# Modulation and first norm of a two-layer backbone in one stage

## The chip, the cores and the metric

One core of one Trainium2 chip. The metric is the device time of one execution in microseconds, the median of several runs.

## The reference

The kernel computes two layers (a bidirectional SSD mixer, a differential attention, each followed by a PEER expert mixer) for 512 latent and 256 context tokens of width 1024, in float32. What the change touches is the modulation of layer 0 and its first norm:

```python
def rmsnorm(x, g):
    xf = x.astype(jnp.float32)
    y = xf * lax.rsqrt(jnp.mean(xf * xf, axis=-1, keepdims=True) + EPS)
    return (y * g.astype(jnp.float32)).astype(x.dtype)

def modulate(x, g, shift, scale):
    return rmsnorm(x, g) * (1.0 + scale) + shift

def ada_mod(cvec, w, b):
    m = jax.nn.silu(cvec) @ w + b
    return jnp.split(m[..., None, :], 6, axis=-1)
...
        sh1, sc1, g1, sh2, sc2, g2 = ada_mod(c, ada_w[i], ada_b[i])
        csh1, csc1, cg1, csh2, csc2, cg2 = ada_mod(c_ctx, ada_w[i], ada_b[i])
        h = modulate(x, norm_mix_g[i], sh1, sc1)
        hc = modulate(ctx, norm_mix_g[i], csh1, csc1)
```

## The kernel before

The kernel is a row of stages, with a barrier of all engines and freed semaphores between them. The first stage makes the first 4 of 24 blocks of modulation vectors (each from 2 MB of weights: 64 small matmuls on TensorE and 8 for the bias, a copy by VectorE, two stores to device memory); those four blocks hold the shift and scale of the first norm. The second stage loads six tiles of 128 rows, the gain and the shift and scale (broadcast to all 128 partitions), takes the mean of squares on ScalarE, scales and shifts on VectorE, and turns each tile on TensorE into `hT`, the input of the projections that follow. The other 20 blocks are made in the projection stage. All loads and stores of these stages are issued by SyncE on one queue, in the order of the program.

Of the kernel before, what the change touches and what calls it, by code (L numbers as in the profile page):

```python
# [13 lines left out]
ALU = mybir.AluOpType  # L14
ACT = mybir.ActivationFunctionType
# [4 lines left out]
P = 128  # L20
D = 1024
KD = D // P
LAT, CTX = 4, 2
NT = LAT + CTX
T = NT * P
TL = LAT * P
EPS = 1e-6
BANK = 512
# [15 lines left out]
def bcast(ap, shape):  # L44
    return ap.broadcast_to(shape)
# [36 lines left out]
def sbuf(ctx, nc):  # L82

    def allocate(name, shape, dt=F32):
        return ctx.enter_context(nc.sbuf_tensor(f"{name}_{nc.next_id()}", shape, dt))
    return allocate
# [5 lines left out]
def load_modulation_weights(k, sp, g, w, slot, free, value, w_in, b, b_in):  # L92

    if value:
        sp.wait_ge(free, value)
    sp.dma_start(w[:, slot, :], k.ins["ada_w"][g]).then_inc(w_in, 16)
    sp.dma_start(b[:, slot, :], k.ins["ada_b"][:, g * BANK:(g + 1) * BANK]).then_inc(b_in, 16)


def modulate_on_pe(k, bank, w, b, slot, full):  # L100

    nc = k.nc
    for kt in range(KD + 1):
        for j in range(4):
            out = k.ps[32 * j:32 * j + 32, bank, 0:P]
            if kt < KD:
                at = kt * BANK + j * P
                mm = nc.tensor.matmul(out, k.cs[:, kt, :], w[:, slot, at:at + P], start=kt == 0, stop=False)
            else:
                mm = nc.tensor.matmul(out, k.ones[0:1, 0:32], b[:, slot, j * P:(j + 1) * P], start=False, stop=True)  # L110
    mm.then_inc(full, 1)


def store_modulation(k, sp, g, m, slot, ready, value, done):

    sp.wait_ge(ready, value)
    layer, at = g // 12, g % 12 * BANK
    for r in range(2):
        sp.dma_start(k.mods[layer, r, at:at + BANK].rearrange("(j c) -> j c", j=4), m[16 * r:P:32, slot, :]).then_inc(done, 16)


def modulation_stage(k):

    nc, ins = k.nc, k.ins
    RING = ADA_FIRST
    with ExitStack() as ctx:
        sb = sbuf(ctx, nc)
        c = sb("ada_c", [P, KD, 2])
        w = sb("ada_w", [P, RING, KD * BANK])
        b = sb("ada_b", [1, RING, BANK])  # L130
        m = sb("ada_m", [P, RING, P])
        c_in, silu, const_in = k.sem("c_in"), k.sem("silu"), k.sem("const_in")
        w_in = [k.sem(f"ada_w_in{s}") for s in range(RING)]
        b_in = [k.sem(f"ada_b_in{s}") for s in range(RING)]
        ps_full, m_ready, done = k.sem("ada_ps_full"), k.sem("ada_m_ready"), k.sem("ada_done")
        block = ctx.enter_context(nc.Block())

        @block.sync
        def _(sp):
            sp.dma_start(c[:], ins["c_cols"]).then_inc(c_in, 16)  # L140
            for g in range(RING):
                load_modulation_weights(k, sp, g, w, g, None, 0, w_in[g], b, b_in[g])
                if g == 0:
                    sp.dma_start(k.ones[:], ins["ones"]).then_inc(const_in, 16)
            sp.dma_start(k.ident[:], ins["ident"]).then_inc(const_in, 16)
            sp.dma_start(k.tri[:], ins["tri"]).then_inc(const_in, 16)
            for g in range(RING):
                store_modulation(k, sp, g, m, g, m_ready, g + 1, done)
            sp.wait_ge(const_in, 48)
            sp.wait_ge(done, 32 * RING)  # L150

        @block.scalar
        def _(act):
            act.wait_ge(c_in, 16)
            for r in range(2):
                last = nc.scalar.activation(k.cs[:, :, 16 * r:16 * r + 16], bcast(c[:, :, r:r + 1], [P, KD, 16]), ACT.Silu)
            last.then_inc(silu, 1)

        @block.tensor
        def _(pe):  # L160
            pe.wait_ge(silu, 1)
            pe.wait_ge(const_in, 48)
            for g in range(RING):
                pe.wait_ge(w_in[g], 16)
                pe.wait_ge(b_in[g], 16)
                modulate_on_pe(k, g, w, b, g, ps_full)

        @block.vector
        def _(dve):
            for g in range(RING):  # L170
                dve.wait_ge(ps_full, g + 1)
                nc.vector.tensor_copy(m[:, g, :], k.ps[:, g, 0:P]).then_inc(m_ready, 1)


def norm_stage(k, src, layer, gain, shift_at, scale_at, tiles, hT, keep_h, ahead=()):
# [301 lines left out]
def ssd_scan_stage(k, xb, bct, dt, y):  # L477
# [5 lines left out]
    with ExitStack() as ctx:  # L483
# [37 lines left out]
        def _(act):  # L521
# [23 lines left out]
            for n in range(NB - 1):  # L545
                build(n)
# [4 lines left out]
            for n in range(2 * NG):  # L551
                if n + NB - 1 < 2 * NG:
                    build(n + NB - 1)
                exp_seg(n)
# [1150 lines left out]
def build(nc, ins, out, debug=False):  # L1705
    with ExitStack() as top:
        k = Core(nc, top, ins, debug)
        sb = sbuf(top, nc)
        ident, tri, ones = sb("ident", [P, P]), sb("tri", [P, 2, P]), sb("ones", [P, P])
        k.ident, k.tri, k.ones = ident, tri, ones  # L1710
        k.cs = sb("ada_silu", [P, KD, 32])
        modulation_stage(k)
        k.end_stage()
        x1, x2, x3 = k.xs
        with ExitStack() as ctx:
            wide = sbuf(ctx, nc)("y", [P, NT, DI])

            flat = wide[:].rearrange("p t c -> p (t c)")
            hT = flat[:, 0:KD * T].rearrange("p (k c) -> p k c", k=KD)
            w = flat[:, KD * T:KD * T + 4 * KD * P].rearrange("p (s c) -> p s c", s=4)  # L1720
            norm_stage(k, ins["x_all"], 0, ins["norm_mix_g"][0], 0, 1, NT, hT, False)
            k.end_stage()
            with ExitStack() as scan:
                s2 = sbuf(scan, nc)
                xb, bct, dt = s2("xb", [P, NT, DI + MB * P]), s2("bct", [P, 2 * MB, T]), s2("dt", [P, NT, DH])
                ssd_project_stage(k, hT, w, xb, bct, dt)
                k.end_stage()
                ssd_scan_stage(k, xb, bct, dt, wide)
                k.end_stage()
            ssd_output_stage(k, wide, ins["x_all"], x1)  # L1730
            k.end_stage()
        for layer in range(2):
            tiles = NT if layer == 0 else LAT
            src, dst = (x1, x2) if layer == 0 else (x3, out)
            if layer == 1:
                with ExitStack() as ctx:
                    s2 = sbuf(ctx, nc)
                    o, qT, kT, v = s2("o", [P, LAT, D]), s2("qT", [P, AH, TL]), s2("kT", [P, AH, T]), s2("v", [P, NT, D])
                    with ExitStack() as c2:
                        hT = sbuf(c2, nc)("hT_a", [P, KD, T])  # L1740
                        norm_stage(k, x2, 1, ins["norm_mix_g"][1], 0, 1, NT, hT, False)
                        k.end_stage()
                        attention_project_stage(k, hT, qT, kT, v)
                        k.end_stage()
                    attend_stage(k, qT, kT, v, o)
                    k.end_stage()
                    attention_output_stage(k, o, x2, x3)
                    k.end_stage()
            peer_stage(k, layer, tiles, src, dst, layer == 1)
            k.end_stage()  # L1750
# [64 lines left out]
```

## Time and profile before

| | |
|---|---|
| median of 3 runs | 4961.5 us (4953.31 to 4964.98) |
| profiled execution, its own time | 4953.23 us |
| its span | 4951.5 us |
| mean granted clock of TensorE | 0.961 |
| busy: PE, DVE, ACT, POOL | 86%, 57%, 38%, 32% |
| DMA | 305 GB/s over the span |

The span is cut into 40 slices of 124 us; a digit is the busy share of a slice in tenths. The two stages of the change end at 73 us and lie within the first slice:

```profile
## 2 busy tenths in 40 slices
PE   5999899978888888888888886999868888888887
PEld 3665366433433334333343332446533333333332
DVE  2331298236666666666666664206456666666665
ACT  1110265014444444444444443105234444444443
```

### The profile page before, as it was taken

Reading aid. Unit: us, or ns where it says so; the run is one execution under the profiler, and the core shown is the slowest. Engines: PE = TensorE matmul, PEld = TensorE weight load, DVE = VectorE, ACT = ScalarE, POOL = GpSimd, SP = SyncE. Lnnn points to the kernel's source line nnn. Section 1 sums busy time; section 2 is a strip of 40 time slices with the busy share of each in tenths; the row PEclk is TensorE's granted clock in tenths of the full one; section 3 lists DMA queues with packets and bytes.
Section 4 is the critical chain, followed back from the end, with each engine's and each line's share of the span. In section 5 each row is a group of like instructions: output and inputs, shape, how many; then the busy total and the mean of one; then the engine's idle time right before and its main releaser. Section 6 shows DMA issues by size and latency. Waiting matters only on the chain. (4 is left out here: it accounts for less than half of the span.)

```text
span 4951.5 us, 44233 instructions
## 1 busy us (share of the span) xinstructions
PE 4247.2 (86%) x13470; PEld 2075.0 (42%) x13470; DVE 2835.5 (57%) x6696; ACT 1873.2 (38%) x5308; POOL 1596.3 (32%) x1414
## 2 busy tenths in 40 slices
PE   5999899978888888888888886999868888888887
PEld 3665366433433334333343332446533333333332
DVE  2331298236666666666666664206456666666665
ACT  1110265014444444444444443105234444444443
POOL 0000175004444444444444442000034444444443
PEclk8999899989999999999999998999989999999999
DMA  4542000449999999999999997200199999999998
GB/s 192 192 175 100 24 1 1 161 167 420 420 420 419 418 419 414 415 409 419 417 411 419 416 414 319 79 28 2 68 378 419 420 420 418 415 413 418 414 415 349
DMA packets 218686, 1515.00 MB, mean 306 GB/s; under 512 B 25464, under 2 KB 26424, under 8 KB 47824
## 3 DMA queue, kind: packets, MB, share of 16 engines
q0 software_dynamic: 184320, 1342.26, 65.7%
q1 hardware_dynamic: 34128, 169.91, 8.9%
q8 instruction: 108, 1.77, 0.1%
q14 instruction: 130, 1.06, 0.1%
HBM read 1495.20 MB, written 16.88 MB: 305 GB/s over the span
## 5 line engine op out<-in xcount | busy, mean ns | idle before, releaser
L1069 PE MATMUL ps<-pe_ring,pe_diag 128*128 128x512 f32 x5120 | 2489.2, 623 | 489.2 <-ACT pe_diag L1137 481.3
L1024 POOL DMA_INDIRECT pe_ring<-in_peer_uv,pe_ids x1280 | 1388.7, 1085 | 2677.2 <-PE ps L1069 1744.1
L1279 DVE CUSTOM_DVE_ANT_0 pe_ring<-pe_ring,pe_h 128x1024 f32<-128x1024 f32 x1280 | 1568.5, 1225 | 1077.8 <-DMA pe_ring<-in_peer_uv,pe_ids 1077.7
L1069 PEld LDWEIGHTS ps<-pe_ring,pe_diag 128*128 128x128 f32 x5120 | 926.1, 194 | 1898.0 <-ACT pe_diag L1137 1077.0
L1129 ACT ACTIVATE pe_act<-pe_dot 128x1 f32<-128x1 f32 x1280 | 259.5, 203 | 1708.1 <-DVE pe_dot L1279 1706.2
L1137 ACT ACTIVATE pe_diag<-ident,pe_weight 128x128 f32<-128x128 f32 x1280 | 513.8, 401 | 41.9
L1133 ACT ACTIVATE pe_weight<-pe_act,pe_gates 128x1 f32<-128x1 f32 x1280 | 377.3, 295 | 46.6 <-ACT pe_act L1129 0.4
L1039 PE MATMUL ps<-pe_wq,pe_hT 128*128 128x256 f32 x1280 | 293.2, 383 | 1.6 <-ACT pe_hT L1154 1.6
L1039 PEld LDWEIGHTS ps<-pe_wq,pe_hT 128*128 128x128 f32 x1280 | 245.3, 192 | 67.8 <-issue 37.7
L371 PE MATMUL ps<-y 128*128 128x512 f32 (+1 forms) x768 | 256.1, 492 | 6.9 <-DMA y<-in_w_xbc 6.9
L371 PEld LDWEIGHTS ps<-y 128*128 128x128 f32 x768 | 145.6, 192 | 113.2 <-issue 97.0
L911 PE MATMUL ps<-so_w,so_yT 128*128 128x512 f32 x384 | 166.5, 594 | 0.0
L397 PE MATMUL ps<-ip_wz,y 128*128 128x512 f32 x384 | 165.0, 592 | 0.0
L590 POOL TENSOR_TENSOR sc_w<-sc_w,sc_cbm 128x512 f32<-128x512 f32 x96 | 130.5, 1370 | 66.1 <-ACT sc_w L542 66.1
L1425 PE MATMUL ps<-hT_a,ap_w 128*128 128x512 f32 x256 | 123.7, 602 | 6.8 <-DMA ap_rot<-in_rot 6.8
L473 POOL COPY bct<-ip_st 128x512 f32<-128x512 f32 x8 | 4.9, 615 | 385.6 <-ACT ip_st L421 385.6
L452 DVE TENSOR_SCALAR ip_acc<-ip_pad,ip_cw,ip_cb 128x772 f32<-128x772 f32 x24 | 16.4, 683 | 193.3 <-ACT ip_pad L410 193.3
L534 ACT ACTIVATE sc_dtri<-tri,sc_dta 128x128 f32<-128x128 f32 x384 | 121.3, 390 | 11.5 <-DVE sc_dta L696 11.5
L409 ACT ACTIVATE ip_pad<-ps 128x512 f32<-128x512 f32 x24 | 14.4, 598 | 266.5 <-PE ps L371 266.5
L397 PEld LDWEIGHTS ps<-ip_wz,y 128*128 128x128 f32 x384 | 72.9, 190 | 91.4 <-issue 91.4
L911 PEld LDWEIGHTS ps<-so_w,so_yT 128*128 128x128 f32 x384 | 73.0, 191 | 90.0 <-issue 90.0
L572 POOL TENSOR_TENSOR sc_xdt<-xb,dt 128x2048 f32<-128x2048 f32 x12 | 43.4, 3617 | 196.4 <-DVE sc_wend L707 196.4
(211 smaller groups left out, 3754.3 us busy)
## 6 DMA issues: line engine op xcount, KB each, us to landing
ip_wz<-in_ada_w SPq DMA_DIRECT2D x20, 2048.0 KB, 8.1
pe_ring<-in_peer_uv,pe_ids POOLq DMA_INDIRECT x1280, 15.4
pe_wq<-in_peer_q_w SPq DMA_DIRECT2D x16, 1024.0 KB, 18.8
y<-in_w_xbc SPq DMA_DIRECT2D x24, 512.0 KB, 5.0
ada_w<-in_ada_w SPq DMA_DIRECT2D x4, 2048.0 KB, 13.6
ip_wz<-in_w_z SPq DMA_DIRECT2D x4, 2048.0 KB, 7.8
so_w<-in_ssd_out_w SPq DMA_DIRECT2D x4, 2048.0 KB, 18.5
ap_w<-in_w_qk SPq DMA_DIRECT2D x16, 512.0 KB, 3.4
```

The costliest lines, as they stand in the source:

```text
L371: mm = nc.tensor.matmul(k.flat[:, s * 2 * BANK + o:s * 2 * BANK + o + n], w[:, m % RW, kt * P:(kt + 1) * P], hT[:, kt, a:a + n], start=kt ...
L397: mm = nc.tensor.matmul(k.ps[:, 2 + i % 2, :], hT[:, kt, t * P:(t + 1) * P], wz[:, n % 2, kt * BANK:(kt + 1) * BANK], start=kt == 0, stop= ...
L590: nc.gpsimd.tensor_tensor(w[:, n % WS, :].rearrange("p (r e) -> p r e", r=4), w[:, n % WS, :].rearrange("p (r e) -> p r e", r=4), bcast(cb ...
L911: mm = nc.tensor.matmul(k.ps[:, b + n, :], yT[:, t % 2, m, :], w[:, m, n * BANK:(n + 1) * BANK], start=m == 0, stop=m == MX - 1)
L1024: pool.indirect_dma_start(out=ring[:, n % SLOTS, :], out_offset=None, in_=ins[f"peer_uv{layer}"], in_offset=bass.IndirectOffsetOnAxis(ap=i ...
L1039: mm = nc.tensor.matmul(k.ps[:, 0, 0:2 * P], hT[:, t % 2, kt, :], wq[:, at:at + 2 * P], start=kt == 0, stop=kt == KD - 1)
L1069: mm = nc.tensor.matmul(k.ps[:, 3 + 2 * (t % 2) + b, :], diag[:, n % NDIAG, :], ring[:, n % SLOTS, D + b * BANK:D + (b + 1) * BANK], start ...
L1129: nc.scalar.activation(act_out[:, s, e:e + 1], dot[:, s, e:e + 1], ACT.Gelu).then_inc(gelued, 1)
L1133: nc.scalar.activation(weight[:, s, e:e + 1], act_out[:, s, e:e + 1], ACT.Copy, scale=gates[:, s, e:e + 1]).then_inc(weighted, 1)
L1137: nc.scalar.activation(diag[:, n % NDIAG, :], k.ident[:], ACT.Copy, scale=weight[:, s, e:e + 1]).then_inc(diag_ready, 1)
L1279: V.tensor_tensor_reduce(out=ring[:, n % SLOTS, 0:D], in0=ring[:, n % SLOTS, 0:D], in1=h[:, t % 2, :], scale=1.0, scalar=0.0, op0=ALU.mult ...
L1425: mm = nc.tensor.matmul(k.ps[:, 2 * (m % 2), :], w[:, m % RW, kt * P:(kt + 1) * P], hT[:, kt, 0:TL], start=kt == 0, stop=kt == KD - 1)
```

## The change

The modulation stage and the first norm become one stage, `opening_stage`. TensorE waits for `ones` and `ident`, loaded behind the first weight block, and no longer for `tri`. Gain and rows are loaded behind the weights, and then the modulation vectors are stored and loaded back. ScalarE takes the squares of all six tiles, VectorE one mean and one reciprocal for all, with one root between them. Drains on VectorE are semaphore waits. The transposes use banks 4 to 7. `norm_stage` stays for the later norms; the helpers `load_modulation_weights`, `modulate_on_pe` and `store_modulation` are unchanged.

```diff
-def modulation_stage(k):
+def opening_stage(k, hT):
...
         @block.sync
         def _(sp):
             sp.dma_start(c[:], ins["c_cols"]).then_inc(c_in, 16)
-            for g in range(RING):
-                load_modulation_weights(k, sp, g, w, g, None, 0, w_in[g], b, b_in[g])
-                if g == 0:
+            for n in range(RING):
+                load_modulation_weights(k, sp, n, w, n, None, 0, w_in[n], b, b_in[n])
+                if n == 0:
                     sp.dma_start(k.ones[:], ins["ones"]).then_inc(const_in, 16)
-            sp.dma_start(k.ident[:], ins["ident"]).then_inc(const_in, 16)
-            sp.dma_start(k.tri[:], ins["tri"]).then_inc(const_in, 16)
-            for g in range(RING):
-                store_modulation(k, sp, g, m, g, m_ready, g + 1, done)
-            sp.wait_ge(const_in, 48)
+                    sp.dma_start(k.ident[:], ins["ident"]).then_inc(const_in, 16)
+            sp.dma_start(g[:], ins["norm_mix_g"][0].partition_broadcast(P)).then_inc(g_in, 16)
+            for t in range(NT):
+                sp.dma_start(x[:, t, :], ins["x_all"][t]).then_inc(x_in[t], 16)
+            sp.dma_start(k.tri[:], ins["tri"]).then_inc(tri_in, 16)
+            for n in range(RING):
+                store_modulation(k, sp, n, m, n, m_ready, n + 1, done)
             sp.wait_ge(done, 32 * RING)
+            for r in range(2):
+                for dst, at in ((sc, 1), (sh, 0)):
+                    sp.dma_start(dst[:, r, :], k.mods[0, r, at * D:(at + 1) * D].partition_broadcast(P)).then_inc(mod_in[r], 16)
+            sp.wait_ge(tri_in, 16)
 
         @block.scalar
         def _(act):
...
             last.then_inc(silu, 1)
+            for t in range(NT):
+                act.wait_ge(x_in[t], 16)
+                if t:
+                    act.wait_ge(squared, t)
+                nc.scalar.activation(sq[:], x[:, t, :], ACT.Square, accum_out=ss[:, t:t + 1]).then_inc(squared, 1)
+            act.wait_ge(var, 1)
+            nc.scalar.activation(sd[:], sd[:], ACT.Sqrt).then_inc(root, 1)
+            for t in range(NT):
+                act.wait_ge(turned, t + 1)
+                at = 4 + 2 * (t % 2)
+                nc.scalar.activation(hT[:, :, t * P:(t + 1) * P], k.flat[:, at * BANK:(at + 2) * BANK].rearrange("p (k c) -> p k c", k=KD),
+                                     ACT.Copy).then_inc(copied, 1)
 
         @block.tensor
         def _(pe):
             pe.wait_ge(silu, 1)
-            pe.wait_ge(const_in, 48)
+            pe.wait_ge(const_in, 32)
...
+            for t in range(NT):
+                pe.wait_ge(h_ready, t + 1)
+                if t >= 2:
+                    pe.wait_ge(copied, t - 1)
+                at = (4 + 2 * (t % 2)) * BANK
+                for kt in range(KD):
+                    mm = nc.tensor.transpose(k.flat[:, at + kt * P:at + (kt + 1) * P], x[:, t, kt * P:(kt + 1) * P], k.ident[:])
+                mm.then_inc(turned, 1)
 
         @block.vector
         def _(dve):
...
+            dve.wait_ge(squared, NT)
+            V.tensor_scalar(sd[:], ss[:], 1.0 / D, EPS, ALU.mult, ALU.add).then_inc(var, 1)
+            dve.wait_ge(root, 1)
+            V.reciprocal(rs[:], sd[:]).then_inc(inv, 1)
+
+            def scale(r):
+
+                dve.wait_ge(mod_in[r], 32)
+                V.scalar_tensor_tensor(out=sc[:, r, :], in0=sc[:, r, :], scalar=1.0, in1=g[:], op0=ALU.add, op1=ALU.mult).then_inc(sc_ready, 1)
+
+            dve.wait_ge(g_in, 16)
+            dve.wait_ge(inv, 1)
+            for t in range(NT):
+                r = t // LAT
+                if t % LAT == 0:
+                    scale(r)
+                dve.wait_ge(sc_ready, r + 1)
+                V.scalar_tensor_tensor(out=x[:, t, :], in0=x[:, t, :], scalar=rs[:, t:t + 1], in1=sc[:, r, :], op0=ALU.mult, op1=ALU.mult).then_inc(
+                    scaled, 1)
+                dve.wait_ge(scaled, t + 1)
+                V.tensor_tensor(x[:, t, :], x[:, t, :], sh[:, r, :], ALU.add).then_inc(h_ready, 1)
...
-        modulation_stage(k)
-        k.end_stage()
...
-            norm_stage(k, ins["x_all"], 0, ins["norm_mix_g"][0], 0, 1, NT, hT, False)
+            opening_stage(k, hT)
             k.end_stage()
```

## Rows read from the trace of the kernel before

**Rows 1.** Timeline, 0 to 45 us: start, duration (us), engine, line, operation.

```profile
24.59 3.64 PE L108 MATMUL ps<-ada_w,ada_silu 128*32 128x128 f32 x64 [24.59 <-DMA tri<-in_tri]
...
35.71 0.29 DVE L172 COPY ada_m<-ps 128x128 f32<-128x128 f32 x1 [1.94 <-PE ps L110]
39.05 0.33 SPq L203 DMA_DIRECT2D n_x<-in_x_all  x1
```

**Rows 2.** Timeline, 45 to 70 us, VectorE: first scale, first and last row tile.

```profile
47.31 1.23 DVE L249 SCALAR_TENSOR_TENSOR n_sc<-n_sc,n_g 128x1024 f32<-128x1024 f32 x1 [3.31 <-DMA n_sh<-mods]
...
51.55 1.28 DVE L262 SCALAR_TENSOR_TENSOR n_x<-n_x,n_rs,n_sc 128x1024 f32<-128x1024 f32 x1
...
67.97 1.23 DVE L264 TENSOR_TENSOR n_x<-n_x,n_sh 128x1024 f32<-128x1024 f32 x1
```

**Rows 3.** Busy time by 5 us windows; the last three columns: clock, DMA share, GB/s.

```profile
15.00:20.00 5.00, 0.00 (x0) 0.00 (x0) 0.00 (x0) 0.00 (x0) 0.00 (x0) 1.00 1.02 436
20.00:25.00 5.00, 0.41 (x9) 0.44 (x13) 0.00 (x0) 0.00 (x0) 0.00 (x0) 1.00 0.63 256
```

More of the change, by code:

```diff
@@ L131, in modulation_stage @@
         m = sb("ada_m", [P, RING, P])
-        c_in, silu, const_in = k.sem("c_in"), k.sem("silu"), k.sem("const_in")
+        x, sq, g = sb("n_x", [P, NT, D]), sb("n_sq", [P, D]), sb("n_g", [P, D])
+        sh, sc = sb("n_sh", [P, 2, D]), sb("n_sc", [P, 2, D])
+        ss, sd, rs = sb("n_ss", [P, NT]), sb("n_sd", [P, NT]), sb("n_rs", [P, NT])
+        c_in, silu, const_in, tri_in = k.sem("c_in"), k.sem("silu"), k.sem("const_in"), k.sem("tri_in")
         w_in = [k.sem(f"ada_w_in{s}") for s in range(RING)]
@@ L135, in modulation_stage @@
         ps_full, m_ready, done = k.sem("ada_ps_full"), k.sem("ada_m_ready"), k.sem("ada_done")
+        x_in = [k.sem(f"n_x_in{t}") for t in range(NT)]
+        g_in, mod_in = k.sem("n_g_in"), [k.sem(f"n_mod_in{r}") for r in range(2)]
+        squared, var, root, inv, sc_ready = k.sem("n_squared"), k.sem("n_var"), k.sem("n_root"), k.sem("n_inv"), k.sem("n_sc_ready")
+        scaled, h_ready, turned, copied = k.sem("n_scaled"), k.sem("n_h_ready"), k.sem("n_turned"), k.sem("n_copied")
         block = ctx.enter_context(nc.Block())
@@ L161, in _ @@
             pe.wait_ge(silu, 1)
-            pe.wait_ge(const_in, 48)
[L163 to L166, printed above, removed]
+            pe.wait_ge(const_in, 32)
+            for n in range(RING):
+                pe.wait_ge(w_in[n], 16)
+                pe.wait_ge(b_in[n], 16)
+                modulate_on_pe(k, n, w, b, n, ps_full)
+            for t in range(NT):
[6 more added lines that the diff above has]
+                mm.then_inc(turned, 1)
         @block.vector
         def _(dve):
-            for g in range(RING):
-                dve.wait_ge(ps_full, g + 1)
-                nc.vector.tensor_copy(m[:, g, :], k.ps[:, g, 0:P]).then_inc(m_ready, 1)
+            V = nc.vector
+            for n in range(RING):
+                dve.wait_ge(ps_full, n + 1)
+                V.tensor_copy(m[:, n, :], k.ps[:, n, 0:P]).then_inc(m_ready, 1)
+            dve.wait_ge(squared, NT)
[16 more added lines that the diff above has]
+                V.tensor_tensor(x[:, t, :], x[:, t, :], sh[:, r, :], ALU.add).then_inc(h_ready, 1)
 def norm_stage(k, src, layer, gain, shift_at, scale_at, tiles, hT, keep_h, ahead=()):
```

## The prediction

> At the start nothing overlaps: each stage waits for what the one before made, so time saved there ends the kernel sooner, unless a later wait absorbs it.
>
> Before, TensorE starts the modulation only at 24.6 us, when tri, queued behind all four weight blocks, has landed; the last copy ends at 36.0 us (35.71 + 0.29), and the norm's first load is issued at 39.05 us, 3.05 us later [rows 1]. DVE makes the first scale at 47.3 us and ends the last shift at 69.2 us (67.97 + 1.23) [rows 2].
>
> The change removes three things from this path. TensorE starts with the first block, so that after the last block lands, about 24.3 us, only one block's work is left. Four took 11.1 us, one 2.8; with the copy, the last is ready at about 27.4 us [rows 1]. But the stores queue behind gain, rows and tri, about 3.8 MB. At the 430 GB/s of the weight loads these take 9 us after the weights' last bytes, near 22.4 us, so to about 31.4 us [rows 3]. With some 2 us for the last store to be reported, the vectors are asked for near 33.5 us, where the norm's loads began at 39.05. Scale and shift for latent rows, 1.05 MB, need 2.5 us of transfer and nearly 3 us of issue and latency (an estimate): DVE starts near 38.8 us, 8.5 us sooner.
>
> Second, DVE's chain. Before, 21.9 us from 47.3 to 69.2. After, means, table load and roots are done: two scales of 1.23 us and six pairs of 1.28 + 1.23 us, with small gaps, make 18.2 us, 3.7 us less [rows 2]. The transposes and the last copy behind it stay. Sum 12.2 us; I take 11.5 us, for sharing among the four loads.
>
> The strongest way to the other side: the stores, behind the rows, and the broadcasts, no longer overlapped with row loads, give back the whole gain, and TensorE, idle between blocks, works at its lower clock; with two more microseconds lost this way the time is 4964 us, slower.
>
> I predict 4950 us, range 4942 to 4958; runs of before alone spread 12 us, as large as the gain. Faster by over 0.2% (9.9 us) 0.61, within 0.2% 0.36, slower 0.03.

## The result and the profile after

| | before | after |
|---|---|---|
| median | 4960.23 us (20 runs, 4951.47 to 4964.98) | 4951.99 us (20 runs, 4942.67 to 4954.9) |
| profiled execution, its own time | 4953.23 us | 4945.51 us |
| its span | 4951.5 us | 4943.7 us |
| mean granted clock | 0.961 | 0.96 |

The ratio is 0.9981, 95% interval [0.9974, 0.9987]: 9.4 us less, between 6.4 and 12.9. The medians differ by 8.2 us.

The single times of a kernel stand in two groups. Of the changed kernel nine lie between 4942.67 and 4945.51 us and eleven between 4951.88 and 4954.9, with none between. Of the kernel before nine lie up to 4956.54 and eleven from 4959.58 on. A median falls into one group or the other, so it can jump by a whole gain of this size. The means of the two lower groups differ by 9.5 us (4953.91, 4944.45), those of the upper by 8.9 (4962.42, 4953.48).

The timeline of the changed kernel, at the places of [rows 1] and [rows 2] (columns as there); the row and store issues of SyncE show the new order:

```profile
9.78 3.64 PE L108 MATMUL ps<-ada_w,ada_silu 128*32 128x128 f32 x64 [9.78 <-DMA ident<-in_ident]
...
17.49 11.34 SPq L119 DMA_DIRECT2D mods<-ada_m  x8
...
20.36 3.53 PE L108 MATMUL ps<-ada_w,ada_silu 128*32 128x128 f32 x64 [3.42 <-DMA ada_w<-in_ada_w]
...
25.14 1.95 PE L108 MATMUL ps<-ada_w,ada_silu 128*32 128x128 f32 x64 [0.87 <-DMA ada_w<-in_ada_w]
...
27.51 0.29 DVE L206 COPY ada_m<-ps 128x128 f32<-128x128 f32 x1 [2.87 <-PE ps L110]
...
34.84 0.33 SPq L162 DMA_DIRECT2D n_sc<-mods  x1
...
37.38 0.19 DVE L210 RECIPROCAL n_rs<-n_sd 128x6 f32<-128x6 f32 x1 [1.34 <-ACT n_sd L177]
40.37 1.23 DVE L215 SCALAR_TENSOR_TENSOR n_sc<-n_sc,n_g 128x1024 f32<-128x1024 f32 x1 [2.80 <-DMA n_sh<-mods]
41.63 1.28 DVE L224 SCALAR_TENSOR_TENSOR n_x<-n_x,n_rs,n_sc 128x1024 f32<-128x1024 f32 x1
...
56.48 1.22 DVE L227 TENSOR_TENSOR n_x<-n_x,n_sh 128x1024 f32<-128x1024 f32 x1
...
59.77 1.02 ACT L181 ACTIVATE y<-ps 128x1024 f32<-128x1024 f32 x1 [1.43 <-PE ps L198]
61.67 0.81 SPq L374 DMA_DIRECT2D y<-in_w_xbc  x2
...
65.22 29.95 PE L426 MATMUL ps<-y 128*128 128x512 f32 x87 [5.49 <-DMA y<-in_w_xbc]
```

To be seen: TensorE now waits for weight blocks, not for `tri` behind them; the last block is ready at 27.8 us instead of 36.0. Seven microseconds then pass until the vectors are asked for (34.84), where before 3.9 passed. The reciprocals are ready at 37.6 us, before the vectors land, so VectorE waits for nothing but them, and its chain has no hole: the first scale ends at 41.6 and the first tile starts at 41.63, where before 3.0 us lay between (48.54 to 51.55 in [rows 2]).

The DMA engines now have work up to about 33 us, which the windows show (last three columns: clock, DMA share, GB/s; 0.61 of the last five microseconds are 3 us):

```profile
20.00:25.00 5.00, 3.91 (x72) 3.25 (x72) 0.29 (x1) 0.00 (x0) 0.00 (x0) 0.66 0.97 379
25.00:30.00 5.00, 2.30 (x72) 1.84 (x72) 0.29 (x1) 1.58 (x3) 0.00 (x0) 1.00 1.02 410
30.00:35.00 5.00, 0.00 (x0) 0.00 (x0) 0.00 (x0) 4.49 (x9) 0.00 (x0) 0.58 0.61 240
```

In [rows 3] 20 to 25 us had 256 GB/s, with the weights landed and nothing behind them.

How far each point of the kernel lies ahead of the same point before, in the two profiled executions:

| point | before | after | ahead |
|---|---|---|---|
| VectorE's first scale | 47.3 | 40.4 | 6.9 us |
| VectorE's last shift ends | 69.2 | 57.7 | 11.5 us |
| last turned tile copied | 72.2 | 60.8 | 11.4 us |
| first matmul of the projection | 78.0 | 65.2 | 12.8 us |
| first copy of a projected block | 91.5 | 77.4 | 14.1 us |
| last copy of the projection | 567.3 | 553.2 | 14.1 us |
| last output step of the scan | 862.0 | 850.7 | 11.3 us |
| first expert product of PEER | 1105.9 | 1096.1 | 9.8 us |
| end | 4951.5 | 4943.7 | 7.8 us |

### The profile page after: what moved, and what is told of

The parts are those of the page before. It is cut to its first block and busy times, and to the rows that moved or that the text cites. A ratio compares the mean times of both kernels' runs of the same rounds, so it can differ in the third digit from the quotient of the medians.

```text
span 4943.7 us, 44182 instructions
## 1 busy us (share of the span) xinstructions
PE 4254.2 (86%) x13470; PEld 2079.3 (42%) x13470; DVE 2834.6 (57%) x6686; ACT 1872.7 (38%) x5303; POOL 1599.9 (32%) x1414
## 5 line engine op out<-in xcount | busy, mean ns | idle before, releaser
L589 ACT ACTIVATE sc_dtri<-tri,sc_dta 128x128 f32<-128x128 f32 x384 | 121.4, 391 | 11.5 <-DVE sc_dta L751 11.5
## 6 DMA issues: line engine op xcount, KB each, us to landing
pe_wq<-in_peer_q_w SPq DMA_DIRECT2D x16, 1024.0 KB, 19.1
```

## The experiments

Ratios are those to the kernel before, run on the same chip. For the first four kernels its median was 4954.19 us (31 runs, 17 of them at 4954.19 or below), for the last two 4961.67 us (15 runs, 12 of them from 4959.9 on). Between kernels of nearly equal time the profile's points decide, not the medians.

### Only the constants moved

This is the kernel before, with its two stages.

```diff
                 if g == 0:
                     sp.dma_start(k.ones[:], ins["ones"]).then_inc(const_in, 16)
-            sp.dma_start(k.ident[:], ins["ident"]).then_inc(const_in, 16)
-            sp.dma_start(k.tri[:], ins["tri"]).then_inc(const_in, 16)
+                    sp.dma_start(k.ident[:], ins["ident"]).then_inc(const_in, 16)
+            sp.dma_start(k.tri[:], ins["tri"]).then_inc(tri_in, 16)
...
-            sp.wait_ge(const_in, 48)
+            sp.wait_ge(tri_in, 16)
...
-            pe.wait_ge(const_in, 48)
+            pe.wait_ge(const_in, 32)
```

> Two stages as before; only the constants move: ident behind the first weight block, tri waited for by no engine until the stage ends. Theory A (the early start of TensorE is a term of its own): first matmul near 9.8 us instead of 24.6, last modulation copy near 27.8 instead of 36.0, last turned row copied near 64 instead of 72.2; 8 us less, so about as fast as the changed kernel (4952 us). Theory B (what gains is that rows load under the modulation and the means are batched): under 3 us less, 4957 us or more.

Measured: 4953.73 us (11 runs), ratio 0.9987 [0.9978, 0.9997]. Timeline of this kernel:

```profile
9.70 3.64 PE L108 MATMUL ps<-ada_w,ada_silu 128*32 128x128 f32 x64 [9.70 <-DMA ident<-in_ident]
...
25.15 3.15 PE L108 MATMUL ps<-ada_w,ada_silu 128*32 128x128 f32 x64 [3.43 <-DMA ada_w<-in_ada_w]
...
28.95 0.29 DVE L172 COPY ada_m<-ps 128x128 f32<-128x128 f32 x1 [6.86 <-PE ps L110]
32.29 0.33 SPq L203 DMA_DIRECT2D n_x<-in_x_all  x1
...
40.77 1.22 DVE L249 SCALAR_TENSOR_TENSOR n_sc<-n_sc,n_g 128x1024 f32<-128x1024 f32 x1 [3.63 <-DMA n_sh<-mods]
```

The last turned tile is copied at 65.6 us, 6.6 us ahead of before; 8 were expected. The last block came at 29.2 us, not 27.8: its matmuls ran in part at the lower clock (3.15 us against 1.95). The ratio's 6.4 us agrees. So the early start is worth over half of the stage's gain by itself, which theory B excludes for the stage; for the whole time the interval (1.5 to 10.9 us) leaves both theories room.

### The changed kernel with TensorE late

```diff
-                    sp.dma_start(k.ident[:], ins["ident"]).then_inc(const_in, 16)
+            sp.dma_start(k.ident[:], ins["ident"]).then_inc(const_in, 16)
+            sp.dma_start(k.tri[:], ins["tri"]).then_inc(const_in, 16)
             sp.dma_start(g[:], ins["norm_mix_g"][0].partition_broadcast(P)).then_inc(g_in, 16)
...
-            pe.wait_ge(const_in, 32)
+            pe.wait_ge(const_in, 48)
```

> The changed kernel with TensorE waiting again for ident and tri behind all four weight blocks. Theory A: first matmul near 24.6 us, last modulation copy near 36, vectors asked for near 39, last turned row copied near 65: the stage ends 4.2 us later than with the change (60.8 us) and still 7 us sooner than before; 4956 us. Theory B: no more than 1 us slower than the changed kernel, 4953 us.

Measured: 4952.39 us (11 runs), ratio 0.9992 [0.9983, 1.0001]. Timeline of this kernel:

```profile
24.54 3.41 PE L108 MATMUL ps<-ada_w,ada_silu 128*32 128x128 f32 x64 [24.54 <-DMA tri<-in_tri]
...
36.74 0.29 DVE L205 COPY ada_m<-ps 128x128 f32<-128x128 f32 x1 [3.61 <-PE ps L110]
...
39.13 0.33 SPq L162 DMA_DIRECT2D n_sc<-mods  x1
...
44.86 1.22 DVE L214 SCALAR_TENSOR_TENSOR n_sc<-n_sc,n_g 128x1024 f32<-128x1024 f32 x1 [7.28 <-DMA n_sh<-mods]
...
64.25 1.02 ACT L180 ACTIVATE y<-ps 128x1024 f32<-128x1024 f32 x1 [1.43 <-PE ps L197]
```

The stage's last copy ends at 65.3 us: 7.0 ahead of before and 4.5 behind the change, as theory A had it; theory B allowed 1 us. By the ratio the kernel takes 4.0 us less than before, with an interval from 0.5 more to 8.4 less, which decides nothing. Here only 2.1 us pass from the last block (37.0) to the asking for the vectors, and 1.1 of them from the issue of the last store (38.06) to its report, since the rows have landed. So what is left of the change without the early start wins 7.0 us, and the early start adds 4.5 to it; alone it won 6.6. The two halves overlap: blocks that are ready early find the rows still under way, and 7.0 us pass to the asking instead of 2.1.

### The changed kernel with means tile by tile

```diff
-            dve.wait_ge(squared, NT)
-            V.tensor_scalar(sd[:], ss[:], 1.0 / D, EPS, ALU.mult, ALU.add).then_inc(var, 1)
-            dve.wait_ge(root, 1)
-            V.reciprocal(rs[:], sd[:]).then_inc(inv, 1)
...
             for t in range(NT):
                 r = t // LAT
...
+                if t == LAT:
+                    scales(1)
+                if t + 1 < NT:
+                    mean(t + 1)
+                dve.wait_ge(root, t + 1)
+                V.reciprocal(rs[:, t:t + 1], sd[:, t:t + 1])
+                dve.drain()
...
```

ScalarE takes a square, and the root of the tile before it, in turn, as in `norm_stage`. VectorE's drains come back with it, in the place of the semaphore waits.

> The changed kernel with VectorE's and ScalarE's sequence of before: mean, root and reciprocal tile by tile, with drains. Rows still load under the modulation. If the batched means carry 4.6 us as the two traces have it (VectorE from first scale to last shift 21.9 us before, 17.3 after): 65 us end of the stage, 4 to 5 us slower, 4956 us. If most of that was the late rows and the table load in the chain, which the early rows cure alone: about 2 us slower, 4954 us.

Measured: 4945.19 us (9 runs), ratio 0.9977 [0.9967, 0.9987]; the expectation was 4954 to 4956. The median lies in the lower group here. Timeline of this kernel:

```profile
40.38 1.23 DVE L216 SCALAR_TENSOR_TENSOR n_sc<-n_sc,n_g 128x1024 f32<-128x1024 f32 x1 [10.74 <-DMA n_sh<-mods]
...
58.25 1.23 DVE L232 TENSOR_TENSOR n_x<-n_x,n_sh 128x1024 f32<-128x1024 f32 x1
...
60.91 1.02 ACT L183 ACTIVATE y<-ps 128x1024 f32<-128x1024 f32 x1 [0.34 <-PE ps L200]
```

VectorE's chain took 19.1 us (40.38 to 59.48), against 17.3 with the change and 21.9 before, and the stage ended 1.1 us later than with the change. So of the 4.6 us by which the chain shrank, 2.8 come from the rows' early landing and the table load ahead of the chain, and 1.8 from the batch and the missing drains together. That such a kernel is not slower in its median shows how little a median tells here.

Its profiled execution ended at 4949.2 us, and shows why. The lead over before was 11.9 us up to 385 us and 2.1 us from 402 us on. PE's timeline there, this kernel first, then the changed kernel:

```profile
379.64 18.28 PE L447 MATMUL ps<-ip_wdt,y 128*128 128x64 f32 x96 [0.96 <-ACT ip_pad L470]
```

```profile
377.40 10.93 PE L442 MATMUL ps<-ip_wdt,y 128*128 128x64 f32 x96 [0.96 <-ACT ip_pad L465]
```

and the windows of the same two stretches, in the same order:

```profile
380.00:385.00 5.00, 5.00 (x36) 5.00 (x35) 4.70 (x5) 0.32 (x1) 1.69 (x2) 0.74 0.99 423
385.00:390.00 5.00, 5.00 (x25) 5.00 (x25) 0.10 (x1) 0.85 (x1) 0.96 (x2) 0.50 0.52 223
390.00:395.00 5.00, 5.00 (x26) 5.00 (x25) 0.00 (x0) 0.00 (x0) 0.00 (x0) 0.50 0.01 3
395.00:400.00 5.00, 5.00 (x17) 3.83 (x17) 0.56 (x1) 0.00 (x0) 0.00 (x0) 0.50 0.00 0
```

```profile
378.00:383.00 5.00, 5.00 (x47) 5.00 (x47) 4.56 (x5) 0.19 (x2) 1.69 (x2) 1.00 1.00 429
383.00:388.00 5.00, 5.00 (x47) 5.00 (x47) 0.00 (x0) 0.74 (x1) 0.96 (x2) 1.00 0.47 200
```

The granted clock fell to half during the 96 small matmuls of dt and stayed there into the 512-column ones: 9.9 us lost, near the distance of the two groups (8.5 us between their means before, 9.0 with the change).

### The rows on a queue of their own

```diff
-            for t in range(NT):
-                sp.dma_start(x[:, t, :], ins["x_all"][t]).then_inc(x_in[t], 16)
...
             last.then_inc(silu, 1)
+            act.wait_ge(w_in[RING - 1], 16)
+            for t in range(NT):
+                act.dma_start(x[:, t, :], ins["x_all"][t]).then_inc(x_in[t], 16)
```

> The changed kernel with the six row loads issued by ScalarE, on a queue of their own, once the last weight block has landed; the stores no longer stand behind them in SyncE's queue. If the queue's order is what held the last store from its issue at 28.4 us to its report at 34.8: vectors asked for near 31 us, VectorE starts near 38 instead of 40.4, the time 2 us less, 4950 us. If the DMA engines' work as such holds them, whatever queue it comes from: vectors asked for at 34 or later, no gain or a loss of 1 to 2 us.

Measured: 4952.85 us (11 runs), ratio 0.9986 [0.9977, 0.9996]. SyncE's timeline of this kernel:

```profile
13.89 14.89 SPq L119 DMA_DIRECT2D mods<-ada_m  x8
33.38 0.33 SPq L160 DMA_DIRECT2D n_sc<-mods  x1
```

and ScalarE's square of the sixth row tile, which starts when that tile has landed:

```profile
35.90 1.06 ACT L176 ACTIVATE n_sq<-n_x 128x1024 f32<-128x1024 f32 x1
```

The vectors were asked for 1.5 us earlier than with the change, not 3.8, and VectorE started at 39.6 instead of 40.4 us. The last store was issued by 28.8 us and reported just before 33.38, 2.5 us ahead of the last row tile: it no longer waits for the whole of the rows, but it shares the DMA engines with them. From its issue to its report pass 4.6 us, against 6.0 with the change and 1.1 with TensorE late, where the DMA engines were idle. So of the 4.9 us of delay 1.4 go away with the place in SyncE's queue, and 3.5 stay with the shared engines. The edit also starts the rows later, from 25.06 us on, when the last weight block has landed, so that more of them meets the last store; what a second queue with rows asked for early would do was not run. In the whole time no gain shows.

### Both kernels with most of the dt matmuls left out

These two kernels leave out seven eighths of a sum, so their output is not that of the reference; they serve to compare times.

```diff
             for t in range(NT):
-                for kt in range(KD):
+                for kt in range(1):
                     mm = nc.tensor.matmul(k.flat[:, t * DH:(t + 1) * DH], hT[:, kt, t * P:(t + 1) * P], wdt[:, kt * DH:(kt + 1) * DH],
-                                          start=kt == 0, stop=kt == KD - 1)
+                                          start=kt == 0, stop=True)
```

On the kernel before:

> The kernel before, with 12 instead of 96 of the 64-column matmuls that make dt (one eighth of the sum over the width is computed; the rest is left out), about 9.5 us of TensorE less. In the runs so far the times of one kernel fall into two groups 9 us apart, and in the one profile that is 9.9 us behind after the projection, these 96 matmuls took 18.3 us at the clock of 1.2 GHz instead of 10.9. Theory C (this stretch makes the two groups): one group remains, all times within 5 us, near 4943 us. Rival (the groups have another source): times still spread 10 us or more in two groups.

On the changed kernel:

> The changed kernel with the same cut of the dt matmuls (one eighth of the sum is computed), to be set beside the kernel before with that cut. Theory C1 (what the opening gains, 11.4 us at its end and 12.8 at the first projection matmul, reaches the end of the kernel): 11 to 13 us faster than the kernel before with the cut. Theory C2 (part is given back in later stages, as the 14.1 us of the projection became 11.4 in the scan and 7.8 at the end of the profiled pair): 7 to 9 us faster.

Measured: before with the cut 4949.03 us (11 runs, 4947.06 to 4952.64), the change with the cut 4937.18 us (5 runs, 4934.21 to 4940.31); ratios 0.9977 [0.9968, 0.9986] and 0.9952 [0.9938, 0.9965]. Each kernel's times now lie in one group, 5.6 and 6.1 us wide, slightly over the 5 expected, where those of the change without the cut span 12.2 with a hole of 6.4. With eleven runs the rival falls for the kernel before; for the change five runs in one group say less. The dt stretch is not the only source of spread: with TensorE late three of eleven times (4949.18, 4951.12 and 4952.39 us) lay between the groups at either end. The absolute level was 6 us off for the kernel before (4943 expected): the weights of the next step, asked for at the same point, had not landed, and TensorE, after that wait, ran at the lower clock (0.55 granted from 395 to 400 us; with the change and the cut, 0.68 from 380 to 385). Both kernels have this loss, and the lead in their profiles is 13.5 us ahead of it and behind it. PE's timeline of the kernel before with the cut:

```profile
392.61 1.55 PE L387 MATMUL ps<-ip_wdt,y 128*128 128x64 f32 x12 [0.96 <-ACT ip_pad L410]
397.04 28.21 PE L397 MATMUL ps<-ip_wz,y 128*128 128x512 f32 x59 [2.88 <-DMA ip_wz<-in_w_z]
```

The medians of the two differ by 11.9 us, the means of their single times by 12.3 with a standard error of 1.1. C1 stands, C2 falls, for these two kernels. In their profiled executions the lead is 12.1 us at the stage's last copy, 13.5 from the first projected block to the last output of the scan, and 12.3 at the end: nothing is lost in the scan.

## Why the prediction was right

The prediction was 4950 us, range 4942 to 4958, faster; measured were 4951.99 us and a ratio of 0.9981, 9.4 us less (6.4 to 12.9). The main cause is the one it named. The opening runs on a chain of waits: weights, modulation blocks on TensorE, stores, vectors loaded back, VectorE's chain over the rows. With the change its last step ends 11.4 us sooner (60.8 us instead of 72.2), and most of that reaches the end of the kernel.

How much of it does is blurred by one later stretch. The projection stage has 96 small matmuls of 64 columns (they make dt, the step sizes of the scan), and the single times of each kernel stand in two groups about 9 us apart. In one of six profiles, of a variant, TensorE's clock fell during these matmuls, which cost 9.9 us. With 84 of the 96 left out in both kernels each had one group of times, and the medians stood 11.9 us apart.

The gain was forecast too large: 11.5 us, against 9.4 by the ratio. It is 0.19% of the time, and so falls into the case "within 0.2%", which had a chance of 0.36, and not into the likelier one. That the time comes out nearer than the gain is in part luck: the sum started from 4961.5 us, a median of three runs, where twenty gave 4960.23.

Point by point:

- *TensorE starts with the first block, and the last is ready near 27.4 us.* It came at 27.8 us, 8.2 us sooner than before. With the constants moved alone, in the two-stage kernel, the opening ended 6.6 us sooner and the kernel took 4953.73 us (ratio 0.9987); with the change but TensorE still waiting for the last constant, it ended 7.0 us sooner than before and 4.5 us later than with the change. So the early start is worth 6.6 us alone and 4.5 on top of the rest; the two halves overlap and do not add up.
- *The stores queue behind gain and rows; the vectors are asked for near 33.5 us.* It was 34.84 us. The mechanism was right, the size 1.3 us short: the bytes were forecast to be through at 31.4 us, and the DMA engines were busy up to about 33. The rows' squares, which need them landed, ran up to 35.8 us, and the last store, issued by 28.8 us, was reported just before 34.84. This gives back part of the early start. From the last block to the asking 7.0 us pass, against 3.9 before, and against 2.1 where TensorE started late and the rows had landed.
- *That the queue's order holds the stores* was half of it. With the rows on ScalarE's queue the last store took 4.6 us from its issue to its report instead of 6.0, and the vectors were asked for at 33.38, 1.5 us sooner; with TensorE late and the DMA engines idle it took 1.1. The larger part is that the store shares the engines with the rows. The Trainium skill, "DMA: Bandwidth & Descriptors", under "Issuing engines are not separate DMA queues", says that transfers started by different engines run on the same 16 DMA engines and interleave; by that rule a queue of their own takes away the order and not the sharing, and the trace agrees: the store was reported 2.5 us before the last row tile had landed (35.9 us).
- *VectorE starts near 38.8 us, 8.5 us sooner.* It was 40.4, 6.9 us sooner. This is the term that was mis-sized: 1.3 us of it is the later asking, the rest the four broadcast loads.
- *VectorE's chain shrinks from 21.9 to 18.2 us.* It took 17.3, 4.6 us less instead of 3.7. With mean, root and reciprocal put back tile by tile, and the drains with them, it took 19.1 us: 2.8 us of the gain come from rows that have landed and a table that is loaded before the vectors are there, 1.8 from the batch and the missing drains, which no run separates.
- The two errors cancel, 1.6 us too much and 0.9 too little: the last shift ended 11.5 us sooner, where 12.2 had been summed and 11.5 taken. A sum that comes out is not one whose terms did.
- *That the lead, once won, stays as it is* was assumed and not examined, and is where 11.5 became 9.4. It grew first, in the profiled pair: by 1.4 us, since the first projection weights landed 3.6 us after they were asked for instead of 5.1, and by 1.3 more, since fewer of the first projection matmuls ran at the lower clock. Then it shrank: from 14.1 to 11.3 us in the scan, to 9.8 by the first expert product, and to 7.8 at the end. For what is lost behind the scan no run shows a cause.
- *The clock as a cost to the early start*, named in the strongest way to the other side, showed, but small: of the four blocks the first had its 64 matmuls in 3.64 us, as before, the third in 3.53 instead of 1.95, and the last, which alone stands in the chain, ran at full clock. With the constants moved alone the last one took 3.15 us. What that scenario needed, the whole gain given back, did not come.

The loss in the scan goes with the clock, as the rows at either level show. In the changed kernel TensorE ran at a granted clock of 0.66 over ten microseconds in which the scan fills, and at 1.00 in the ten before and the ten behind (columns: window, its length, busy us of PE, PEld, DVE, ACT and POOL, granted clock, DMA share, GB/s):

```profile
607.00:617.00 10.00, 9.94 (x37) 6.50 (x36) 5.42 (x19) 2.95 (x9) 10.00 (x7) 0.66 0.01 2
```

and ScalarE's timeline shows it waiting for that TensorE:

```profile
613.58 0.60 ACT L597 ACTIVATE sc_w<-ps 128x512 f32<-128x512 f32 x1 [6.67 <-PE ps L671]
```

In the kernel before, some 14 us behind, the low clock lasted half as long and came earlier in the scan, with 1.00 from 620 to 630 us:

```profile
610.00:620.00 10.00, 8.56 (x31) 4.88 (x30) 6.30 (x7) 4.75 (x14) 10.00 (x5) 0.83 0.00 1
```

The kernel with the rows on another queue had 0.66 there too and lost 2.7 us; those with the constants moved alone, with TensorE late, with means by tile, and the pair without most of the dt matmuls had 0.83 and lost nothing. No run changed the clock alone, so the cause is read from these profiles and not shown by an experiment. Whether the changed kernel always loses there or did so in this execution cannot be told from one profile of it. That its runs gain 9.4 us and the pair with the cut 11.9 would fit a steady loss, and so would the groups: the means of the lower ones lie 9.5 us apart with a standard error of 0.6, those of the pair with the cut 12.3 with 1.1. This stays open.

## What to carry to other kernels

Before merging stages, look at what the first matmul waits for: here a constant that no early step reads, queued behind 8 MB of weights, was worth 6.6 us by itself, with a few lines moved, where the whole change won 11.4. Bytes brought forward into an idle stretch are free only until something small and urgent has to pass them; here the stores of the vectors waited behind 3.7 MB of rows and gain, and a queue of their own gave back only 1.5 us. Price two halves of a change each alone and each on top of the other: here they won 6.6 and 7.0 us, and together 11.4. And when a gain is under half a per cent, look at the single times first: if they stand in groups, find the stretch that makes them and take it out of both kernels, and the comparison becomes sharp.

## What the runs showed of the hardware

- A chain of small matmuls can drop TensorE's clock in one execution and not in the next. The 96 matmuls of 64 columns took 10.93 us at a granted clock of 1.00 in the profiles of before, of the change and of three variants, and 18.28 us in one, with 0.74 from 380 to 385 us and 0.50 after it (the kernel with means tile by tile), the engine shown busy throughout in both cases. The lower clock of 1.2 GHz then lasted into the large matmuls behind, 9.9 us in all. With 12 such matmuls instead of 96 the two groups of times, 9 us apart, were gone (11 runs of the kernel before, 5 of the changed one). The Trainium skill, "TensorE: Matmul & The Clock Gate", under "What's actually happening", says that the gate's window runs freely and does not begin anew with a kernel; by that rule the same program meets it at another phase each time, which would fit the groups; no run here shows the phase itself.
- SyncE's issue of a transfer, 0.3 to 0.9 us for those begun in the first 8 us, took up to 3.7 us when many stood ahead of it. The sixth row load came with 11.7 MB asked for and some 3.3 MB of them moved (an estimate from the GB/s of the windows), and the constant and the 2 KB store behind it took over 3 us each as well (SyncE's timeline of the changed kernel):

```profile
10.65 3.68 SPq L155 DMA_DIRECT2D n_x<-in_x_all  x1
...
17.49 3.13 SPq L119 DMA_DIRECT2D mods<-ada_m  x1
```

  The first store thus went out at 17.5 us, though its block was ready at 14.3. It cost nothing here, since the last block was ready only at 27.8.
- A 2 KB store beside a stream of loads is slow whichever queue the loads stand in: from its issue to its report 1.1 us with the DMA engines idle, 4.6 with 3.1 MB of rows on another queue, 6.0 behind them in its own.
